# Three feed-forward blocks: each three pairs of tiles by seven block products instead of eight

## What was changed

Blocks 0, 1 and 3 (not block 2) take tiles 2+3, 5+6 and 8+9 as pairs. Over a pair, the inputs (2 groups of 128 tokens x 2 halves of the width) times the weights (2 halves x 512 gate or 512 up columns) is a 2 x 2 by 2 x 2 block product, and it is made by the Winograd form of Strassen's scheme: seven products of 12 matmuls instead of eight. The four sums of token blocks are made once in each feed-forward block. Two of the sums of weight blocks (`t1`, `t3`) are made by a GpSimd-issued DMA that adds a block onto a loaded one; two (`t2`, `t4`) by VectorE. Five sums of results are made by VectorE from PSUM. The other tiles are computed as before, their gate/up banks are 0 and 2 in place of 0 and 1, and the order of the down products, turns, loads and splits follows the list of slots. The loop is unrolled in the three blocks. The sums use buffers that held other data, and semaphores used before are taken over. The core of the diff:

```diff
+WIDE_FFNS = (0, 1, 3)
...
+FFN_UNITS = {f: [("R", i) for i in range(FTILES)] if f not in WIDE_FFNS else
+             [("R", 0), ("R", 1), ("S", 2), ("R", 4), ("S", 5), ("R", 7), ("S", 8), ("R", 10)] for f in range(4)}
+def ffn_slots(f):
+    units, slots = FFN_UNITS[f], []
+    for at, (kind, tile) in enumerate(units):
+        before = [("o", t) for t in range(units[at - 1][1] if at else 0, tile)]
+        if kind == "R":
+            slots += [("g0", tile), ("g1", tile)] + before
+        else:
+            slots += [(step, tile) for step in ("b11", "t1", "t2")] + before +                 [(step, tile) for step in ("t3", "b21", "t4", "b22")]
+    return slots + [("o", FTILES - 1)]
...
+        wide_silu, wide_up = ([big[:, 6 * SLOTW + (2 * i + tt) * 512:6 * SLOTW + (2 * i + tt + 1) * 512] for tt in range(TT)]
+                              for i in range(2))
+        wide_raw = {"b11": bigs(0), "t2": bigs(0), "t4": bigs(0), "t3": bigs(1), "b21": bigs(2), "b22": bigs(3),
+                    "t1": hf[:, :, :].rearrange("p k t -> p (k t)")}
+        WIDE_HOME = {"t1": 0, "b11": 1, "t3": 2, "b22": 3, "b21": 4}
+        WIDE_SOURCE = {"t1": (0, 1), "b11": (0, 0), "t3": (0, 1), "b22": (1, 1), "b21": (1, 0)}
+        WIDE_ADDED = {"t1": (0, 0), "t3": (1, 1)}
+        WIDE_SUMS = {"t2": 1, "t4": 2}
+        token_flat = bigs(7)
...
+        def wide_block(f, tile, half, g):
+            w_in = A["ffn_w_in_2"][f // 2, f % 2].rearrange("(k p) c -> p k c", p=P)
+            return w_in[:, 4 * half:4 * half + 4, tile * CW + g * FF:(tile + 2) * CW + g * FF]
+        def wide_pool(pool, f, tiles):
+            for tile in tiles:
+                for step in ("t1", "t3"):
+                    wide_landed(pool, step, f, tile)
+                    pool.dma_start(wide_raw[step].rearrange("p (k c) -> p k c", k=4),
+                                   wide_block(f, tile, *WIDE_ADDED[step]), accum_op=ALU.add)                        .then_inc(S(f"{step}_added"), 16)
...
+            if f in WIDE_FFNS:
+                def ring(kind, i):
+                    n = SLOT[f, kind, i]
+                    last = max(m for m in range(n % WRING, n, WRING) if slot_loads(m))
+                    sp.wait_ge(S("w_lo"), last + 1)
+                    if kind == "o":
+                        sp.dma_start(w_raw[n % WRING][:, :].rearrange("p (a d) -> p a d", a=2), w_out[:, 2 * i:2 * i + 2, :])\
+                          .then_inc(S(f"w_loaded{n % WRING}"), 16)
+                        return
...
+                def wide(block, i):
+                    if i == 2:
+                        sp.wait_ge(S("slot_done"), base + (f == 0))
+                    else:
+                        sp.wait_ge(S("w_lo"), SLOT[f, "t4" if block == "b11" else block, i - 3] + 1)
+                        if block == "t1":
+                            wide_summed(sp, "t2", f, i - 3)
+                    sp.dma_start(wide_raw[block].rearrange("p (k c) -> p k c", k=4), wide_block(f, i, *WIDE_SOURCE[block]))                      .then_inc(S(f"wide_loaded{WIDE_HOME[block]}"), 16)
+                ring("g0", 1)
+                ring("g1", 1)
+                ring("o", 0)
+                wide("t1", 2)
+                wide("b11", 2)
+                wide("b22", 2)
+                wide("t3", 2)
+                wide("b21", 2)
+                for i in (2, 5, 8):
+                    ring("o", i - 1)
+                    ring("g0", i + 2)
+                    ring("g1", i + 2)
+                    if i < 8:
+                        wide("t1", i + 3)
+                        wide("t3", i + 3)
+                    ring("o", i)
+                    if i < 8:
+                        ring("o", i + 1)
+                        wide("b11", i + 3)
+                        wide("b22", i + 3)
+                        wide("b21", i + 3)
+                ring("o", FTILES - 2)
+                ring("o", FTILES - 1)
+                return
...
+            def block(tile, step, b, a_hi, a_lo, start, stop):
+                n = SLOT[f, step, tile]
+                pe.wait_ge(S("w_lo"), n + 1)
+                wh, wl = (w[n % WRING][:, :].rearrange("p (k c) -> p k c", k=4) for w in (w_hi, w_lo))
+                for k in range(4):
+                    for m, (a, w) in enumerate(((a_hi, wh), (a_hi, wl), (a_lo, wh))):
+                        mm = pe.matmul(bank[b][:, :], a[:, k, :], w[:, k, :], start=(start and k == 0 and m == 0),
+                                       stop=(stop and k == 3 and m == 2), skip_group_check=True)
+                mm.then_inc(S("slot_done"), 1)
+            def of_tokens(tt, half):
+                return [a[:, 4 * half:4 * half + 4, tt * P:(tt + 1) * P] for a in (hh, hl)]
+            def of_sums(i):
+                return token_hi[:, i, :, :], token_lo[:, i, :, :]
+            def wide_products(tile):
+                w = wide_number(f, tile)
+                def summed(count):
+                    pe.wait_ge(S("ffn_sum"), EARLIER["ffn_sum"] + 5 * w + count)
+                block(tile, "b11", 0, *of_tokens(0, 0), True, False)
+                pe.wait_ge(S("token_sum"), EARLIER["token_sum"] + WIDE_FFNS.index(f) + 1)
+                block(tile, "t1", 3, *of_sums(0), True, False)
+                block(tile, "t2", 1, *of_sums(1), True, False)
+                n = SLOT[f, "o", tile - 1]
+                down_wait(n, tile - 1)
+                for part in range(4):
+                    mm = down(n, n % WRING, False, False, part)
+                mm.then_inc(S("slot_done"), 1)
+                summed(1)
+                block(tile, "t3", 1, *of_sums(2), False, False)
+                pe.wait_ge(S("gate_copy"), EARLIER["gate_copy"] + w + 1)
+                block(tile, "b21", 0, *of_tokens(0, 1), False, True)
+                summed(2)
+                block(tile, "t4", 1, *of_tokens(1, 1), False, True)
+                summed(3)
+                block(tile, "b22", 3, *of_sums(3), False, True)
...
+            def ordinary_products(tile):
+                n = SLOT[f, "g0", tile]
+                gate_up(n, 0, n % WRING, (0, 2))
+                wide_turn(tile - 2)
+                gate_up(n + 1, 1, (n + 1) % WRING, (0, 2))
+                wide_down(tile - 2)
+                wide_down(tile - 1)
+                turn_act(tile, 2)
...
+            last_n = base + FFN_COUNT[f] - 1
+            if f in WIDE_FFNS:
+                for tile in (2, 5, 8):
+                    wide_products(tile)
+                    if tile < 8:
+                        ordinary_products(tile + 2)
+                n = SLOT[f, "g0", FTILES - 1]
+                gate_up(n, 0, n % WRING, (0, 2))
+                wide_turn(8)
+                gate_up(n + 1, 1, (n + 1) % WRING, (0, 2))
+                wide_down(8)
+                n += 1
+                down_wait(n + 2, FTILES - 2)
+                if f == 3:
+                    turn_residual(0)
+                    turn_residual(1)
...
+            if f in WIDE_FFNS:
+                for k in range(KT):
+                    a = act.activation(fm(token_flat)[:, k, :], xf[:, k, :], ACT.Copy, scale=col(GAIN[norm], k))
+                a.then_inc(S("token_sum_hi"), 1)
...
+                act.wait_ge(S("token_sum_hi"), EARLIER["token_sum_hi"] + 3 * WIDE_FFNS.index(f) + 2)
+                act.activation(token_hi_flat, token_sum_flat, ACT.Copy).then_inc(S("token_sum_hi"), 1)
...
+                for tile in (2, 5, 8):
+                    at = SLOT[f, "b11", tile]
+                    if tile > 2:
+                        act_round(tile - 1, 2)
+                    hi.upto(at + 2)
+                    gate_copy(tile)
+                    hi.upto(at + 7)
+                    wide_silu_out(tile, 0)
+                    hi.upto(at + 9)
+                    wide_silu_out(tile, 1)
+                    hi.upto(at + 10)
+                    wide_round(tile)
+                    hi.upto(at + 11)
+                    silu(tile + 2, SLOT[f, "g0", tile + 2], (0, 2))
+                    if tile < 8:
+                        hi.upto(at + 13)
...
+            def token_sums():
+                dve.wait_ge(S("token_sum_hi"), EARLIER["token_sum_hi"] + 3 * WIDE_FFNS.index(f) + 1)
+                a11, a21, a12, a22 = (fm(token_flat)[:, 4 * half:4 * half + 4, tt * P:(tt + 1) * P]
+                                      for half in range(2) for tt in range(TT))
+                first, second, third, fourth = (token_sum[:, i, :, :] for i in range(4))
+                o(dve.tensor_tensor(first, a21, a22, ALU.subtract))
+                o(dve.tensor_tensor(third, a11, a21, ALU.subtract))
+                o.wait()
+                o(dve.tensor_tensor(second, first, a11, ALU.subtract))
+                o.wait()
+                o(dve.tensor_tensor(fourth, a12, second, ALU.add))
+                o.wait()
+                dve.sem_inc(S("token_sum_hi"), 1)
+            def token_rest():
```

(174 more changed lines are left out.)

75 lines of the change are left out of this document (54 added, 21 removed).

## The program it belongs to

```python
def rms_norm(x, g, eps=NORM_EPS):
    xf = x.astype(jnp.float32)
    y = xf * lax.rsqrt(jnp.mean(xf * xf, axis=-1, keepdims=True) + eps)
    return (y * g.astype(jnp.float32)).astype(x.dtype)

def swiglu(h, w_in, w_out):
    gate, up = jnp.split(h @ w_in, 2, axis=-1)
    return (jax.nn.silu(gate) * up) @ w_out
...
    for l in range(DEPTH_2):
        x = x + 0.5 * swiglu(rms_norm(x, ffn_norm[l, 0]), ffn_w_in[l, 0], ffn_w_out[l, 0])
...
        x = x + 0.5 * swiglu(rms_norm(x, ffn_norm[l, 1]), ffn_w_in[l, 1], ffn_w_out[l, 1])
```

## The kernel as it stood

| | |
|---|---|
| median of 3 runs | 2088.99 us |
| the profiled execution | 2088.07 us |
| its span in the profile | 2086.1 us |
| TensorE busy | 1893.1 us (91%) |
| VectorE busy | 1322.1 us (63%) |
| ScalarE busy | 808.6 us (39%) |
| GpSimd busy | 603.4 us (29%) |

### Profiler output for the unedited kernel

How to read it: one execution, slowest core, us unless ns; L and a number is a source line. 1 busy time by engine, 2 the same in 40 slices (tenths; PEclk the granted TensorE clock), 3 DMA queues, 4 the chain that set the end, 5 groups by cost and what they waited for, 6 DMA issues and landing times.

```text
span 2086.1 us, 30419 instructions
## 1 busy us (share of the span) xinstructions
PE 1893.1 (91%) x11687; PEld 1382.8 (66%) x11687; DVE 1322.1 (63%) x2197; ACT 808.6 (39%) x1285; POOL 603.4 (29%) x650
## 2 busy tenths in 40 slices
PE   6999888898777777789999999999999999989999
PEld 3997854443222222238888788888887788778887
DVE  4877796776667667556546766465547554686454
ACT  2436433222212211215445473454445544575443
POOL 1000267777777777742000004240000000020000
PEclk9999999999999999999999999999999999999999
DMA  9982599999999999997654330056555555415553
GB/s 356 357 293 93 182 350 407 409 409 409 410 409 409 409 410 407 409 352 221 193 181 141 101 101 4 12 177 197 182 181 182 181 182 185 157 62 182 185 195 104
DMA packets 251470, 510.35 MB, mean 245 GB/s; under 512 B 14810, under 2 KB 165036, under 8 KB 248284
## 3 DMA queue, kind: packets, MB, share of 16 engines
q1 hardware_dynamic: 173802, 233.95, 34.0%
q0 software_dynamic: 74416, 270.83, 32.8%
q10 hardware_dynamic: 3138, 4.00, 0.6%
HBM read 507.68 MB, written 1.05 MB: 244 GB/s over the span
## 4 chain that ended last, share of the span: by engine, by line
PE 59%; DMA 16%; POOL 8%; DVE 8%; issue 4%; ACT 3%; SPq 0%; ACTq 0%; DVEq 0%; POOLq 0%
PE bank_pair L760 23%; PE bank_pair L794 11%; PE bank_pair L443 10%; DMA hf<-in_peer_v,aux 6%; POOL big L1978 5%; DMA big<-in_peer_v,aux 5%; PE bank_pair L1850 3%; DMA big<-in_peer_u,aux 2%; DMA aux<-in_peer_u,aux 2%; PE bank_pair L3225 2%; PE bank_pair L2720 1%; POOL hf L1978 1%; POOL aux L1978 1%; DVE big L2096 1%; DVE w_lo L354 1%
## 5 line engine op out<-in xcount | busy, mean ns | idle before, releaser
L354 DVE TENSOR_TENSOR w_lo<-w_raw,w_hi 128x2048 fp32r<-128x2048 f32 x196 | 449.2, 2293 | 257.7 <-ACT w_hi L349 257.3
L349 ACT ACTIVATE w_hi<-w_raw 128x2048 fp32r<-128x2048 f32 x196 | 374.6, 1912 | 223.8 <-PE bank_pair L760 108.5
L1850 PE MATMUL bank_pair<-big 128*128 128x512 f32 x676 | 335.5, 620 | 93.8 <-DMA big<-in_peer_v,aux 85.3
L1850 PEld LDWEIGHTS bank_pair<-big 128*128 128x128 f32 x676 | 115.7, 190 | 291.4 <-DMA big<-in_peer_v,aux 196.7
L2096 DVE SCALAR_TENSOR_TENSOR big<-big,bank_pair 128x1024 f32<-128x1024 f32 x172 | 209.8, 1220 | 128.4 <-DMA big<-in_peer_u,aux 127.5
L760 PE MATMUL bank_pair<-w_hi,hh 128*128 128x512 f32 x704 | 277.5, 396 | 3.1 <-DVE x L1654 1.7
L760 PE MATMUL bank_pair<-w_lo,hh 128*128 128x512 f32 x704 | 273.1, 390 | 0.0
L760 PE MATMUL bank_pair<-w_hi,hl 128*128 128x512 f32 x704 | 265.6, 390 | 0.2 <-DVE hl L695 0.2
L1978 POOL DMA_INDIRECT big<-in_peer_v,aux x172 | 166.9, 970 | 67.0 <-issue 30.1
L1978 POOL DMA_INDIRECT big<-in_peer_u,aux x172 | 162.4, 944 | 74.6 <-issue 46.3
L443 PE MATMUL bank_pair<-hh,w_hi 128*128 128x256 f32 x560 | 160.8, 287 | 2.1 <-ACT big L2991 1.2
(11 more groups left out here) (516 smaller groups left out, 3253.8 us busy)
## 6 DMA issues: line engine op xcount, KB each, us to landing
w_raw<-in_ffn_w_in SPq DMA_DIRECT2D x176, 512.0 KB, 4.7
w_raw<-in_ffn_w_out SPq DMA_DIRECT2D x44, 1024.0 KB, 4.9
big<-in_w_mod SPq DMA_DIRECT2D x24, 1024.0 KB, 8.1
w_raw<-in_w_in SPq DMA_DIRECT2D x22, 1024.0 KB, 9.5
w_raw<-in_rwkv_w_rkv SPq DMA_DIRECT2D x12, 1024.0 KB, 5.3
w_raw<-in_peer_w_query SPq DMA_DIRECT2D x8, 1024.0 KB, 5.9
w_raw<-in_w_kv SPq DMA_DIRECT2D x8, 1024.0 KB, 5.1
w_raw<-in_w_out SPq DMA_DIRECT2D x4, 1024.0 KB, 5.1
```

Source lines behind the costliest of these rows:

```text
L349: act.activation(to, w_raw[i][:, :], ACT.Copy).then_inc(S("w_hi"), 1)
L354: dve.tensor_tensor(lo, w_raw[i][:, :], hi.bitcast(F32), ALU.subtract).then_inc(S("w_lo"), 1)
L1850: mm = pe.matmul(bank[4 + 2 * tt + half][:, :], diag[:, r % VDIAGS, :], ring_rows[turn % RROWS][:, half * 512:(half + 1) * 512], start=(r ...
```

## On the chip

About level: a run takes 0.39% more time than it did.

Over 35 runs of each, the changed kernel took 2099.89 us in the median (2093.51 to 2113.58), the kernel before 2092.12 us (2087.72 to 2103.57). The ratio is 1.0039, with a 95% interval of 1.0026 to 1.0053: slower by 0.4%, 5 to 11 us. The profiled execution took 2099.63 us with a span of 2097.9 us, 11.8 us over the span before.

A forecast was written before the change was run, and what follows sets the result against it. TensorE was taken to bound the feed-forward stretches: 24.8 us saved over nine pairs, less about 2 us of stalls and 1 us for the residual's turns, net about 22 us faster. Predicted 2067 us, range 2062 to 2083.

The forecast's parts named there:

- the saving: Gate/up matmuls on TensorE: 84 instead of 96 per pair, removing 2.76 us from each; 9 pairs give 24.8 us.
- the load in steady state: A pair plus one ordinary tile: roughly 41 us of VectorE, 27 us of ScalarE in 47 us; data about 255 GB/s.
- The margins of half a microsecond: Fourth product's operand ready in 4.9 us plus handovers against 5.5 us; similar margins at third product and next tile's first product.
- that the token sums hide behind the 5.5 us half tiles: Eight small ScalarE copies, four VectorE sums and one split were to hide behind the 5.5 us half tiles.
- that all other stalls come to about 2 us over nine pairs: Few stalls expected from the tight operand margins: about 2 us over nine pairs.
- The residual's turns: In the last block, the residual's turns were to cost 1 us.
- that the transfers fit because bursts near 400 GB/s are seen: Feed-forward data rises from 9 to 12 MB, about 255 GB/s; bursts near 400 GB/s are seen, so average load fits.
- The other side: VectorE's chain or adding transfers late, each pair waits some 4 us; nine lose 36 us, about 2100 us; slower 0.09.

## Review

### Why the prediction was wrong

**The main cause of the outcome.** The change saves on TensorE nearly what was forecast and pays it back, and more, in eight waits at the edges of the three blocks, in one collision of transfers, and in the slow clock behind four of these nine. The forecast saving is 24.8 us. Against it stand 21.1 us of new waits, and 17.1 us at the 1.2 GHz level. TensorE was idle in 1.6 us of the latter anyway; in the other 15.5 us a matmul took 0.427 us instead of 0.227 us, which costs 7.2 us. That makes +3.5 us. Measured in the blocks is +7.8 us; 1.5 us of the difference is that a period fell by 2.6 us and not by 2.76, and 2.8 us are not assigned. The proof is the kernel in which only the order of work is changed (last slot rounded before the last turn's wait, first SiLU ahead of the token copies, the next stage's small weights loaded after the last pair's data): 0.9957 of the kernel before (0.9934 to 0.9980), where the changed kernel is at 1.0039 (1.0026 to 1.0053). With the preparation of the token sums left out as well it is at 0.9923 (0.9894 to 0.9952), and the three blocks are 17.9 us shorter than in the kernel before.

**Right: the saving.** The prediction took 12 x 0.230 = 2.76 us per pair from the busy time of a stretch over its matmuls, not from the 0.39 us of one record. The period of three tiles fell from 50.4 to 47.8 us, so a pair saves 2.6 us.

**Right: the load in steady state.** Forecast were 41 us of VectorE, 27 us of ScalarE and 255 GB/s in a period; measured were 38.8 us, 27.1 us and 264 GB/s. The margins of half a microsecond that it named between products held: in blocks 1 and 3 only the first period lost anything, 0.7 and 0.9 us.

**Wrong: that the token sums hide behind the 5.5 us half tiles (24 matmuls each).** This is the step that failed in all three blocks. ScalarE works through its queue in order, and eight copies of together 3.3 us stood in front of the first SiLU, which the first turn needs: 2.8 us of wait in each block. Putting the SiLU first did not cure it: the wait came back as 2.5 and 1.3 us at the next products of block 1. With the token sums left out of the kernel with the new order, block 1's head (first gate/up matmul to first block product) fell from 32.5 to 28.7 us and the block from 182.7 to 178.8 us, block 3 from 183.7 to 180.4 us. So their price is 3 to 4 us in each of these two blocks (in block 1 with 1.6 us for the slow clock behind the wait), where the prediction had nothing; in block 0, 3.4 us of new waits in the first pair hid the gain. In sum VectorE has time in the head (24.4 us of work in 32.5 us); it lacks it at the end: in block 1 of the kernel with the new order VectorE works almost without a pause from the first token sum to the first block product, the first tile's last split stands behind the four sums and a weight split, and TensorE waits 1.9 us for it.

**Wrong: that all other stalls come to about 2 us over nine pairs.** The prediction looked for stalls inside the pairs and not at the last tile. In blocks 0 and 1 the changed code rounds the last weight slot only behind the last turn; the line that does it early stands in the branch for block 3 alone. The wait was 2.7 us in each. With that line run in all three blocks the two waits are gone, and the last part of blocks 0 and 1, from the third pair on, took 54.4 us instead of 57.5 and 59.1. The residual's turns cost 0.7 us where the prediction allowed 1 us.

**Wrong: that the transfers fit because bursts near 400 GB/s are seen.** They fit on average. In block 0 the seven loads of the next stage's small weights (2.3 MB) fell into the burst of the first pair, and its adding transfer (the one that adds a block onto a loaded one) took 22.1 us instead of some 14; TensorE waited 5.4 us, the granted clock was 0.50 for 6.8 us from 1.4 us before the end of that wait, and the period was 56.4 us instead of 47.8. Moved behind the adding transfers, the same loads left TensorE waiting 6.2 us before the third pair. With the two other changes of order in both kernels, block 0 took 192.7 us with the loads in that place and 183.1 us with the loads held back until no pair loads. The prediction did not ask what else loads in that stretch.

**Left out: the clock.** The sum counted a wait at its length. Behind four of the waits the granted clock was 0.50 for 3.4 to 6.8 us. What it costs is seen in two heads with the same 2.8 us wait: 33.3 us in block 1, with 3.4 us of slow clock, 31.7 us in block 3, with none. Block 2, whose code was not touched, took 186.0 us without and 187.6 us with such a stretch. The Trainium skill, TensorE: Matmul & The Clock Gate, section "Terms", puts the penalty at the throttled time times one minus the clock's ratio. By that rule 3.4 us at half clock cost an estimated 1.7 us; the trace is near it, with 1.6 us.

**The other side.** The way in which the prediction saw it end slower (the margins inside each pair gone, some 4 us for every pair, about 2100 us) did not happen, and that the measured median of 2099.89 us is that number is chance. The loss had another shape: few waits, the long ones of 2.7 to 5.4 us, where the order of work changes at the start and end of a block.

**What stays open.** The stretch between blocks 0 and 1 grew by 3.3 us: an additional 3.4 us of slow clock there accounts for some 1.6 us, the rest is unexplained, and this part took 253 to 257 us in the kernels run. 2.8 us of the blocks' growth are not assigned. With the new order and no small weights in flight, but the token sums left out, the first pair of block 0 still waited 3.4 us for one of its own weight blocks; no run tells how to avoid it.

### What to carry to other kernels

When a change speeds up the steady loop of the bounding engine, cost the first and the last iteration by themselves, queue by queue: an in-order engine that gets preparation work ahead of the first dependent operation, or whose last early step is dropped, stalls the bounding engine once per stage, and a few such waits outweighed a gain of 2.6 us per period here. List all transfers that are issued in the stretch, those of the next stage too, before the average rate is taken as proof of room. Add the slow clock to each wait of TensorE, and judge an edit by the place where the wait stood: two of the edits here left the time as it was and only moved a wait.

### What the runs showed of the hardware

An adding transfer of this kind (issued by GpSimd, 1 MB, float32) is slow. While only the adding transfers of a pair ran, the windows view of the changed kernel gives 213 GB/s at full DMA engines; a few microseconds later, when only the rest of them ran beside plain loads, 346 GB/s:

```profile
1053.50:1057.00 3.50, 3.50 (x16) 2.69 (x15) 3.43 (x2) 3.22 (x2) 0.05 (x1) 1.00 1.13 213
1062.00:1070.00 8.00, 8.00 (x41) 6.68 (x40) 4.58 (x5) 3.02 (x4) 0.00 (x0) 1.00 1.06 346
```

Plain loads reach 380 to 410 GB/s in the transfers' row of block 1 above. So, as an estimate from these rates, a 1 MB adding transfer uses the engines about as long as 2 MB of plain load, and the average of 264 GB/s hid a DMA share of 0.84. GpSimd's queue alone does not explain it: in the kernel before, which has no adding transfer, that queue (software_dynamic in the page) moved 270.83 MB in 32.8% of the 16 engines' span, and the other (hardware_dynamic) 233.95 MB in 34.0%. Of how the loads of GpSimd and SyncE meet, the Trainium skill, DMA: Bandwidth & Descriptors, section "Issuing engines are not separate DMA queues", says that they run on the same 16 DMA engines and interleave; the trace agrees: with GpSimd's seven loads in the third pair's burst, the pair's blocks that SyncE issued landed after 24.8 us (median of three) instead of 14.9.

A wait of 2.7 to 2.8 us of TensorE was followed by the 1.2 GHz level in some executions and not in others: at block 3's head not in the changed kernel, but with only the end mended it was.
